# The first mask of a chunk inverse moves from Pool to VectorE

**Profile.** The page is one execution under the profiler, slowest core; times in us unless marked ns, Lnnn a source line. Parts: engine busy times, 40 slices in busy tenths (PEclk is TensorE's granted clock), DMA queues, the critical chain, the costliest instruction groups (busy, mean ns, idle before and its releaser), DMA issues.

```text
span 2838.7 us, 61457 instructions
## 1 busy us (share of the span) xinstructions
PE 2707.7 (95%) x23915; PEld 2262.1 (80%) x23915; DVE 1428.8 (50%) x3265; ACT 1020.6 (36%) x3029; POOL 949.7 (33%) x1025
## 2 busy tenths in 40 slices
PE   7999999999999999999999889899998999999998
PEld 4779769997766668998766777789995679868997
DVE  7665546622243316633542565536616875546641
ACT  2233235422432225522655344325512133334531
POOL 0000117773213206774100002637671000115773
PEclk9999999999999999999999999999998999999998
DMA  5420124444233223443433003534442330123442
GB/s 158 157 76 6 38 76 149 134 144 111 81 110 91 76 80 119 136 142 122 128 106 110 6 6 111 161 121 141 134 140 76 117 116 5 25 71 124 134 145 73
DMA packets 348476, 287.99 MB, mean 101 GB/s; under 512 B 74700, under 2 KB 344573, under 8 KB 347805
## 3 DMA queue, kind: packets, MB, share of 16 engines
q1 hardware_dynamic: 329264, 267.03, 30.5%
q10 hardware_dynamic: 14828, 14.93, 1.6%
q0 software_dynamic: 4096, 2.11, 0.4%
HBM read 263.29 MB, written 20.73 MB: 100 GB/s over the span
## 4 chain that ended last, share of the span: by engine, by line
PE 89%; DVE 5%; issue 3%; ACT 2%; POOL 1%; DMA 0%; ACTq 0%; POOLq 0%; DVEq 0%
PE bank L363 85%; PE bank L3253 1%; PE bank L3276 1%; DVE post_scaled L479 0%; DVE x L482 0%; PE bank L1667 0%; DVE arena L2920 0%; ACT squares L433 0%; DVE small L1482 0%; POOL arena L1711 0%; POOL rstd L422 0%; DVE h L461 0%; PE bank L1649 0%; DVE h L2055 0%; ACTq L1066 0%
## 5 line engine op out<-in xcount | busy, mean ns | idle before, releaser
L363 PE MATMUL bank<-arena 128*128 128x160 f32 (+7 forms) x6090 | 794.2, 293 | 10.8 <-DVE arena L2843 5.1
L363 PEld LDWEIGHTS bank<-arena 128*128 128x128 f32 (+2 forms) x6090 | 690.5, 175 | 36.0 <-issue 14.1
L363 PE MATMUL bank<-arena,weights 128*128 128x160 f32 (+4 forms) x3376 | 675.5, 358 | 8.4 <-DVE arena L1471 6.6
L363 PEld LDWEIGHTS bank<-arena,weights 128*128 128x128 f32 (+2 forms) x3376 | 533.3, 188 | 127.1 <-issue 22.4
L363 PE MATMUL bank<-h,weights 128*128 128x320 f32 (+2 forms) x2576 | 567.9, 373 | 8.4 <-ACT h L448 8.4
L363 PEld LDWEIGHTS bank<-h,weights 128*128 128x128 f32 (+1 forms) x2576 | 431.3, 189 | 127.0 <-issue 17.4
L1711 POOL TENSOR_TENSOR arena<-arena,consts 128x256 f32<-128x256 f32 x30 | 22.9, 764 | 823.0 <-DVE arena L2043 578.3
L363 PE MATMUL bank<-h,arena 64*64 64x64 f32 (+3 forms) x3288 | 217.3, 238 | 2.1 <-DVE h L2055 1.7
L581 POOL TENSOR_TENSOR arena<-weights 128x512 f32<-128x512 f32 x128 | 159.5, 1246 | 173.2 <-DMA weights<-ffn_w_up 82.4
L363 PEld LDWEIGHTS bank<-h,arena 64*64 64x64 f32 (+1 forms) x3288 | 191.2, 147 | 6.6 <-DVE h L2055 2.8
L583 POOL TENSOR_TENSOR arena<-arena,weights 128x512 f32<-128x512 f32 x128 | 160.4, 1253 | 10.0
(11 more groups left out here) (375 smaller groups left out, 3714.3 us busy)
## 6 DMA issues: line engine op xcount, KB each, us to landing
weights<-ffn_w_up SPq DMA_DIRECT2D x88, 1024.0 KB, 5.1
weights<-ffn_w_down SPq DMA_DIRECT2D x32, 1024.0 KB, 5.1
weights<-rw_wrkv SPq DMA_DIRECT2D x24, 1024.0 KB, 5.2
weights<-gdn_w_in SPq DMA_DIRECT2D x24, 1024.0 KB, 5.4
arena<-cache_mla_latent SPq DMA_DIRECT2D x108, 128.0 KB, 2.3
weights<-ffn_w_down SPq DMA_DIRECT2D x16, 768.0 KB, 4.4
weights<-rw_wo SPq DMA_DIRECT2D x8, 1024.0 KB, 5.1
weights<-gdn_wo SPq DMA_DIRECT2D x8, 1024.0 KB, 5.1
```

Source lines behind the costliest of these rows:

```text
L363: return pe.matmul(out, lhsT, rhs, start=first, stop=last, skip_group_check=True)
```

**Old kernel.**

- median of 3 runs: 2839.93 us (2837.18 to 2840.05)
- the profiled execution: 2840.31 us, span 2838.7 us
- TensorE busy: 2707.7 us (95%)
- VectorE busy: 1428.8 us (50%)
- ScalarE busy: 1020.6 us (36%)
- Pool busy: 949.7 us (33%)
- the masks on Pool (L1711): 30, busy 22.9 us
- chain that ended last: PE 89%, DVE 5%, issue 3%, ACT 2%, POOL 1%

**Computes.**

```python
for l in range(DEPTH):
    h = rmsnorm(x, nw[0])
    if kind == 0:   out, sh, S, v_first = rwkv7_time_mix(h, ...)   # S = S*w + (S a) b^T + v k^T, y = S r
    elif kind == 1: ...                                            # latent attention
    else:           out, cb, S = gdn_mix(h, ...)
    x = x + rmsnorm(out, nw[1])
    f, fb = conv_ffn(rmsnorm(x, nw[2]), ...)
    x = x + rmsnorm(f, nw[3])

# in gdn_mix, for each chunk of 64 tokens
A = jnp.where(strict, jnp.einsum('...ik,...jk->...ij', kb, k) * L, 0.0)
Tm = A + jnp.eye(C)
sol = lax.linalg.triangular_solve(Tm, rhs, left_side=True, lower=True, unit_diagonal=True)
```

**Modification.** VectorE makes `off` of both members of a pair at the head of the pair's turn, ahead of level 0, with the same operation and operands. In program order that is behind everything VectorE did for the pair before: the last addition of the earlier pair's level 5, the input blocks of both members and, in GDN ahead of the fifth pair, the operations of `dve_gdn_decayed`. Pool's masks go; Pool's sample work stays in its order, and its last part gets a wait of its own on the products of member 9.

```diff
-        def pool_first_level(pool, l, n):
+        def dve_first_level(dve, l, n):
             un = unit_of(n, l)
-            pool.wait_ge(*at("am", (l, n, 3)))
-            pool.tensor_tensor(un["off"], un["am"][:, :, 0:64], const("hlev0").unsqueeze(1).broadcast_to([P, 4, 64]),
-                               ALU.mult).then_inc(*to("off", (l, n, 0)))
+            dve.wait_ge(*at("am", (l, n, 3)))
+            dve.tensor_tensor(un["off"], un["am"][:, :, 0:64], const("hlev0").unsqueeze(1).broadcast_to([P, 4, 64]),
+                              ALU.mult).then_inc(*to("off", (l, n, 0)))
...
             for g in range(5):
-                for n in group(g):
-                    pool_first_level(pool, l, n)
                 if g in (1, 2):
                     sample_ends(g - 1)
+            pool.wait_ge(*at("amm", (l, 9, 3)))
             for j in range(8):
                 values(j)
...
             for g in range(5):
+                for n in group(g):
+                    dve_first_level(dve, l, n)
                 for lev in levels(2 * g):
                     first, second = group_steps(g, lev)
                     for n in group(g):
...
             dve_gdn_in(dve, l, group(0))
             for g in range(5):
+                for n in group(g):
+                    dve_first_level(dve, l, n)
                 for lev in levels(2 * g):
...
-            for g in range(5):
-                for n in group(g):
-                    pool_first_level(pool, l, n)
             def key_query_mask(h):
```

**Estimate beforehand.** It took the TensorE-VectorE chain of block exchanges in three layers as the bound, delays reaching the end almost whole. Terms 3.4 + 1.8 + 1.4 + 1.4 + 0.5 = 8.5 us, partly absorbed to +7.5, gave 2847.4 us, range 2842 to 2852.

**Effect.** The kernel needs nearly the same time, 0.32% more.

The changed kernel takes 2849.68 us (median of 20 runs) against 2840.39 us before: ratio 1.0032, 95% interval 1.0025 to 1.0039, slower by some 9 us. One of the 20 runs of the kernel before, at 4683.77 us, counts as slow and is left out of the ratio. The profiled execution took 2845.85 us at a mean granted clock of 0.989; its span is 2844.1 us, 5.4 us over that of before (0.986).

What follows compares the result with a forecast made beforehand.

Steps and rivals of the forecast that it cites:

- The second pair waits behind the last addition of the first, 1.1 us in each of three layers, 3.4 us: Second pair, two RWKV layers and GDN: masks follow VectorE's last addition, so TensorE's turns start later, +1.1 us each, 3.4 us.
- In GDN the masks queue behind the input work: 0.6 us for three pairs, 1.4 us for the fifth, 4.3 us with the second: GDN layer: turns end 0.6 us later in first, third and fourth pairs (1.8 us); the fifth's wait adds about 1.4.
- The third to fifth RWKV pairs come out even, the first loses 0.25 us: RWKV layers: turns of pairs three to five begin 0.3 us later but end unchanged, about 0; first pair +0.25 us.
- Where Pool's sample work meets a VectorE mask it costs 0.7 us per RWKV layer, 1.4 us: RWKV layers: Pool's sample work, no longer spaced by masks, runs earlier and may meet VectorE masks, 0.7 us each, 1.4 us.
- Of the sum of 8.5 us some is absorbed, +7.5 us: Whole kernel: losses of 3.4, 1.8, 1.4, 1.4 and 0.5 us make 8.5; partly absorbed, leaving +7.5 us.
- The rival: Pairs where TensorE waits: halved mask time and VectorE freed of Pool's interference save 0.5 us each, 2834 us; faster 0.08.

**Why the prediction was right, and where it was off.**

It forecast 2847.4 us and slower by more than 0.2% as the likeliest outcome, and 2849.7 us was measured, 0.32% slower. The main cause is the masks' place in VectorE's order, not VectorE's added work. Single runs of one kernel spread with TensorE's mean granted clock, by 1.70 us for 0.001, so kernels are compared here at equal clock as well. With all thirty masks kept on VectorE but put straight behind the blocks that they read (the second pair's into a gap ahead of its turn), the kernel took 2844.9 us, 4.8 us less than the change; at equal clock it is 0.4 ± 0.6 us above the kernel before, where the change is 6.5 ± 0.5 us above it. TensorE's wait for the masks rose from 9.3 to 20.8 us in all; some of that only replaces other waits.

- *The second pair waits behind the last addition of the first, 1.1 us in each of three layers, 3.4 us.* Right. The traces show 1.11 us in each of the three layers, and with that pair's masks alone moved up the kernel is 3.2 ± 0.7 us quicker at equal clock; in measured time it was not quicker (2850.7 us).
- *In GDN the masks queue behind the input work: 0.6 us for three pairs, 1.4 us for the fifth, 4.3 us with the second.* Right in mechanism; each member's copy did fall, from 0.69 to 0.16 us, and the turns did come later. In time the layer's share is too large by 1.0 to 1.6 us: alone in GDN the change costs 2.7 ± 0.6 us at equal clock, and putting GDN's masks back on Pool saves 3.3 ± 0.6 us. One gain was left out: in the input work of the second pair the copy is shorter too, and TensorE's wait behind it fell from 1.65 to 1.07 us.
- *The third to fifth RWKV pairs come out even, the first loses 0.25 us.* Right for the fourth: one wait of 0.96 us replaces waits of 0.64 and 0.24 us. The first loses nothing that lasts: its products after level 0 start 3.36 us after the last input block, 3.38 before. The third gained 0.6 us, which was not foreseen: VectorE's addition there had taken 0.92 us beside Pool's sample work and takes 0.41 us now that Pool does that work at 179.77 us, ahead of the chunks.
- *Where Pool's sample work meets a VectorE mask it costs 0.7 us per RWKV layer, 1.4 us.* Right: the two masks of the fifth pair took 2.14 instead of 0.75 us, and holding Pool's work back saved 1.5 ± 0.6 us at equal clock.
- *Of the sum of 8.5 us some is absorbed, +7.5 us.* The step that failed is what the sum left out. At equal clock the loss is 6.5 us, less than forecast; the gain of the third RWKV pair and GDN's smaller cost point that way. The other 2.7 us go with TensorE's clock, which the sum didn't have: the runs of the changed kernel had a mean granted clock of 0.9857 against 0.9873, and 0.0016 at 1.70 us for 0.001 is 2.7 us. The two errors nearly cancelled, so that the forecast came within 2.3 us of the measured time is in part luck.
- The rival, that a shorter mask and a VectorE freed from Pool would win 0.5 us per pair, would need the masks to start as early as Pool's did. They don't in this order; even where they do, no gain showed at equal clock.

What lowers TensorE's clock stays open. The kernels with GDN's masks on VectorE have mean clocks of 0.9837 to 0.9864; the one with RWKV's masks alone on VectorE has 0.9872, as the kernel before (0.9873). So the lower clock goes with GDN's masks on VectorE, but not by a fixed amount: with GDN's masks alone moved it is 0.9852 (2846.6 us), with the same masks placed early 0.9864, and with RWKV's on VectorE as well as GDN's, all placed early, 0.9851. Longer waits of TensorE aren't shown as the cause, and some of the runs speak against them: with all masks placed early TensorE waits 11.7 us for them instead of 20.8, and the clock is no higher than the change's. With GDN's masks alone moved, the clock was 0.83 over 10 us after a wait of 2.15 us ahead of the fourth pair, but 1.00 after the same wait ahead of the third; with these masks placed early it was 0.83 over 10 us in the fifth pair, where no wait in the 20 us before was above 0.79 us. Each kernel has one profile, and that of the change ran at a higher clock (0.989) than that of the kernel before (0.986), so the profiles can't show where the runs lost theirs.

**What to carry to other kernels.**

An operation handed to a quicker engine starts only when that engine's own queue comes to it: before moving it, find what stands ahead of it in the new order, not how long it takes. Here a mask of 0.42 instead of 0.73 us lost, since the slower engine ran it early and unseen; placed straight behind its producer, or in a gap of the new engine, it cost 0.4 ± 0.6 us at equal clock. In measured time that kernel was still 4.5 us slower than the one before, with a lower mean clock whose cause isn't known, so measure the better place as well. Work that the move sets free on the old engine runs earlier, so look for what it will then run beside.

**What the runs showed of the hardware.**

VectorE and Pool held each other up in the stretches named here, where both worked on SBUF. A copy of 128x8 on VectorE took 0.69 us beside Pool's mask and 0.16 us without it; an addition of 0.41 us took 0.92 us, and two masks took 2.14 us instead of 0.75 beside Pool's products of 1.11 us each (1.04 us alone). VectorE's operations that read their block from PSUM kept 0.41 to 0.43 us beside the same Pool work. The Trainium skill, page "SBUF — State Buffer", section "Who interferes with whom", states that a VectorE instruction with two SBUF inputs contends with a GpSimd instruction that reads SBUF, and one with at most one does not outside certain modes; for the masks and the addition, which have two SBUF inputs, and for the operations that read PSUM, this trace agrees, with those numbers. The copy has one SBUF input; whether it ran in one of those modes no run here shows.

A run's time went with its mean clock, 1.70 us for 0.001, and single runs of one kernel spread over 10 us. The lower of the clock's two levels is 1.2 GHz, the other 2.4 GHz; in the changed kernel's trace the GDN layer's fourth pair has 10 us at 0.83 (from 1683 us on), and within them 2 us at 0.50 (from 1686 us on), so a stretch at 0.83 is one partly at the lower level. The Trainium skill, page "TensorE: Matmul & The Clock Gate", Part 1, states that activity of TensorE lifts the clock and idling lets it fall. The traces here don't settle what sets off a fall: one came after a wait of 2.15 us, none after the same wait one pair earlier, and one where no wait was above 0.79 us.
